# Mixing stage of a two-block transformer kernel: PSUM halves in turn, weights split earlier, first gate products ahead of the barrier, inner values split by chunk

## The edit

- TensorE writes the blocks of the mixing in turn to `psG` and `psA`, and waits for the end of the block before the last one instead of the last one. In each block it makes the first gate product and the `w_attn_out` product, both from slot 0, before it waits for slot 1.
- ScalarE and VectorE split slot 0 of the next block's weights before the logarithm of the gates, not behind the sigmoid.
- TensorE signals the barrier and doesn't wait for it; both gate products of block 0 come between that signal and its wait for the 12 split chunks.
- Inner chunks 0 and 1 of `X_m` are split during the last block's sigmoid, chunks 2 to 6 before the second slot of `w_o`, and chunk 7 behind it. The first `w_o` product waits for each chunk by itself.

```diff
-        over()
+        phases += 1
+        pe.drain().then_inc(s_phase, 1)
-        def mix(m, first=False):
+        def mix(m, ps, wait=True, first=False):
+            gate = lambda s: product(0, s, 0, xhi[:, :, META:], xlo[:, :, META:], SEQ, bank=s, ps=ps)
             pe.wait_ge(w_split[0], use("c_mix", m, 0) + 1)
+            if wait:
+                pe.wait_ge(x_end, m - 1)
+            gate(0)
+            if first:
+                pe.wait_ge(w_split[1], use("c_mix", m, 1) + 1)
+                gate(1)
+                pe.wait_ge(x_lo, 12)
+            product(0, 0, KC, X_ah, X_al, SEQ, ks=4, bank=2, ps=ps)
             if not first:
-                pe.wait_ge(x_end, m)
-            product(0, 0, 0, xhi[:, :, META:], xlo[:, :, META:], SEQ, bank=0)
-            product(0, 0, KC, X_ah, X_al, SEQ, ks=4, bank=2)
-            pe.wait_ge(w_split[1], use("c_mix", m, 1) + 1)
-            product(0, 1, 0, xhi[:, :, META:], xlo[:, :, META:], SEQ, bank=1)
-            product(0, 1, KC, X_hh, X_hl, SEQ, bank=3)
-        pe.wait_ge(x_lo, 12)
-        mix(0, True)
-        repeat(pe, 1, 8, mix)
-        pe.wait_ge(x_lo, 12 + KC)
+                pe.wait_ge(w_split[1], use("c_mix", m, 1) + 1)
+                gate(1)
+            product(0, 1, KC, X_hh, X_hl, SEQ, bank=3, ps=ps)
+        def two_mixes(i):
+            mix(2 * i, psG)
+            mix(2 * i + 1, psA)
+        mix(0, psG, wait=False, first=True)
+        mix(1, psA, wait=False)
+        repeat(pe, 1, 4, two_mixes)
# project: the first product of w_o, chunk by chunk
+                    if ready is not None and 2 * b + j == 0:
+                        product_by_chunks(0, s, 0, xh, xl, tok, ready=ready, low=x_lo)
# ScalarE
+        def inner_high(c):
+            act.wait_ge(x_end, c + 1)
+            act.activation(xhi[:, c, META:], X_m[:, c, :], ACT.Copy).then_inc(x_hi, 1)
+        def mix(m, ps, first=False, nxt=None):
-            act.wait_ge(g_done, G0 + g + 3)
-            if not isinstance(m, int) or m:
+            if first:
+                act.wait_ge(g_done, G0 + g + 2)
+            else:
+                high(nxt or "c_mix", b, 0, g + 2)
+                act.wait_ge(g_done, G0 + g + 3)
                 act.wait_ge(x_end, m)
-            softplus_log(X_t[:, :, :], psG[:, 0:2, :]).then_inc(x_l, 1)
+            softplus_log(X_t[:, :, :], ps[:, 0:2, :]).then_inc(x_l, 1)
+            if first:
+                high("c_mix", b, 0, g + 3)
+            if nxt:
+                for c in range(2):
+                    inner_high(c)
             act.wait_ge(x_m, m + 1)
             act.activation(X_t[:, :, :], X_t[:, :, :], ACT.Exp).then_inc(x_s, 1)
-            high(nxt or "c_mix", b, 0, g + 2)
+            if nxt:
+                for c in range(2, KC - 1):
+                    inner_high(c)
             high(nxt or "c_mix", b, 1, g + 4)
# VectorE, in the same order
+        def inner_low(c):
+            dve.wait_ge(x_hi, 12 + c + 1)
+            dve.tensor_tensor(xlo[:, c, META:], X_m[:, c, :], xhi[:, c, META:].bitcast(F32), ALU.subtract).then_inc(x_lo, 1)
+        def mix(m, ps, first=False, nxt=None):
+            if not first:
+                low(nxt or "c_mix", b, 0)
             dve.wait_ge(x_l, m + 1)
...
-            low(nxt or "c_mix", b, 0)
+            if nxt:
+                for c in range(2, KC - 1):
+                    inner_low(c)
             low(nxt or "c_mix", b, 1)
```

More of the change, by code:

```diff
@@ L497, in _, with product @@
         phases = 0
-        def product(par, wslot, k0, xh, xl, tok, ks=KC, bank=None, ready=None, free=None):
+        def product(par, wslot, k0, xh, xl, tok, ks=KC, bank=None, ready=None, free=None, ps=psG):
             if ready is not None:
@@ L505, in product @@
             for b, (lo, hi) in enumerate(halves):
-                out = place(par)[:, b, 0:hi - lo] if bank is None else psG[:, bank + b, 0:hi - lo]
+                out = place(par)[:, b, 0:hi - lo] if bank is None else ps[:, bank + b, 0:hi - lo]
                 for k in range(ks):
@@ L512, in product, with product_by_chunks @@
             mm.then_inc(g_done, 1)
-        def product_by_chunks(par, wslot, k0, xh, xl, tok, ready=None, free=None):
+        def product_by_chunks(par, wslot, k0, xh, xl, tok, ready=None, free=None, low=n_lo):
             halves = [(0, tok)] if tok <= 512 else [(0, tok // 2), (tok // 2, tok)]
@@ L518, in product_by_chunks @@
                 if ready is not None:
-                    pe.wait_ge(n_lo, ready + k + 1)
+                    pe.wait_ge(low, ready + k + 1)
                 wt = slice((k0 + k) * P, (k0 + k + 1) * P)
@@ L672, in _, with project @@
         pair(3, 1, more=False)
-        def project(name, tok, r0, xh, xl, between=None):
+        def project(name, tok, r0, xh, xl, between=None, ready=None):
             for b in range(4):
@@ L683, in project @@
                         pe.wait_ge(r_add, r0 + 2 * b + j - 1)
-                    product(j, s, j * KC, xh, xl, tok)
+                    if ready is not None and 2 * b + j == 0:
+                        product_by_chunks(0, s, 0, xh, xl, tok, ready=ready, low=x_lo)
+                    else:
+                        product(j, s, j * KC, xh, xl, tok)
                     if between and 2 * b + j:
@@ L1151, in turn_tokens @@
             mm.then_inc(e_tr, 1)
-        project("c_o", SEQ, 272, xhi[:, :, META:], xlo[:, :, META:], between=route)
+        project("c_o", SEQ, 272, xhi[:, :, META:], xlo[:, :, META:], between=route, ready=12)
         route(KC - 1)
@@ L1711, in _ @@
             act.activation(dst, src, ACT.Copy).then_inc(x_hi, 1)
-        def mix(m, nxt=None):
+        def inner_high(c):
+            act.wait_ge(x_end, c + 1)
+            act.activation(xhi[:, c, META:], X_m[:, c, :], ACT.Copy).then_inc(x_hi, 1)
+        def mix(m, ps, first=False, nxt=None):
             own.body(m, 2)
@@ L1716, in mix, with two_mixes @@
             b = 0 if nxt else m + 1
-            act.wait_ge(g_done, G0 + g + 3)
-            if not isinstance(m, int) or m:
-                act.wait_ge(x_end, m)
-            softplus_log(X_t[:, :, :], psG[:, 0:2, :]).then_inc(x_l, 1)
+            if first:
+                act.wait_ge(g_done, G0 + g + 2)
+            else:
+                high(nxt or "c_mix", b, 0, g + 2)
+                act.wait_ge(g_done, G0 + g + 3)
+                act.wait_ge(x_end, m)
+            softplus_log(X_t[:, :, :], ps[:, 0:2, :]).then_inc(x_l, 1)
[4 more added lines that the diff above has]
+                    inner_high(c)
             act.wait_ge(x_m, m + 1)
             act.activation(X_t[:, :, :], X_t[:, :, :], ACT.Exp).then_inc(x_s, 1)
-            high(nxt or "c_mix", b, 0, g + 2)
+            if nxt:
+                for c in range(2, KC - 1):
+                    inner_high(c)
             high(nxt or "c_mix", b, 1, g + 4)
-        mix(0)
-        repeat(act, 1, 7, mix)
-        mix(7, "c_o")
+        def two_mixes(i):
+            mix(2 * i, psG)
+            mix(2 * i + 1, psA)
+        mix(0, psG, first=True)
+        mix(1, psA)
+        repeat(act, 1, 3, two_mixes)
+        mix(6, psG)
+        mix(7, psA, nxt="c_o")
         own.end(8)
[L1730 to L1733, removed]
+        inner_high(KC - 1)
         GX = GC + 76
@@ L2421, in _, with two_mixes @@
             dve.tensor_tensor(lo_, src, hi_.bitcast(F32), ALU.subtract).then_inc(x_lo, 1)
-        def mix(m, nxt=None):
+        def inner_low(c):
+            dve.wait_ge(x_hi, 12 + c + 1)
+            dve.tensor_tensor(xlo[:, c, META:], X_m[:, c, :], xhi[:, c, META:].bitcast(F32), ALU.subtract).then_inc(x_lo, 1)
+        def mix(m, ps, first=False, nxt=None):
             own.body(m, 1)
             b = 0 if nxt else m + 1
+            if not first:
+                low(nxt or "c_mix", b, 0)
             dve.wait_ge(x_l, m + 1)
-            dve.scalar_tensor_tensor(out=X_t[:, :, :], in0=psG[:, 0:2, :], scalar=0.0, in1=X_t[:, :, :],
+            dve.scalar_tensor_tensor(out=X_t[:, :, :], in0=ps[:, 0:2, :], scalar=0.0, in1=X_t[:, :, :],
                                      op0=ALU.min, op1=ALU.subtract).then_inc(x_m, 1)
+            if first:
+                low("c_mix", b, 0)
+            if nxt:
+                for c in range(2):
+                    inner_low(c)
             dve.wait_ge(g_done, G0 + GC + 44 + 4 * m + 4)
             dve.wait_ge(x_s, m + 1)
-            own.done(dve.tensor_tensor(X_t[:, :, :], X_t[:, :, :], psG[:, 2:4, :], ALU.mult))
+            own.done(dve.tensor_tensor(X_t[:, :, :], X_t[:, :, :], ps[:, 2:4, :], ALU.mult))
             dst = X_m[:, bass.ds(m, 1), :].rearrange("p a n -> p (a n)")
             dve.tensor_tensor(dst, X_t[:, 0, :], X_t[:, 1, :], ALU.add).then_inc(x_end, 1)
-            low(nxt or "c_mix", b, 0)
+            if nxt:
+                for c in range(2, KC - 1):
+                    inner_low(c)
             low(nxt or "c_mix", b, 1)
-        repeat(dve, 0, 7, mix)
-        mix(7, "c_o")
+        def two_mixes(i):
+            mix(2 * i, psG)
```

(10 more changed lines are left out.)

## What the kernel has to compute

```python
y_a = o_a.reshape(B, L, ATT_WIDTH) @ w_attn_out[layer]        # 512 wide inner
y_h = o_h.reshape(B, L, HGRN_WIDTH).astype(x.dtype) @ w_hgrn_out[layer]   # 1024 wide inner
mixed = jax.nn.sigmoid(gate_a) * y_a + jax.nn.sigmoid(gate_h) * y_h
h = h + mixed @ w_o[layer]
```

## The kernel as it stood

| what | value |
|---|---|
| time, median of 3 runs | 2981.73 us (2981.59 to 2986.43) |
| the profiled execution's own time, and its span | 2988.53 us, 2986.9 us |
| TensorE busy, share of the span | 2681.5 us, 90% |
| VectorE, ScalarE busy | 1376.7 us (46%), 917.3 us (31%) |
| mean granted TensorE clock | 0.929 |
| stretch 2166.50 to 2192.00 (one mixing block): TensorE busy, granted clock | 21.62 of 25.50 us, 0.87 |
| stretch 2345.00 to 2375.00 (product with `w_o`): TensorE busy, granted clock | 30.00 of 30.00 us, 1.00 |
| stretch 1350.00 to 1450.00: TensorE busy, granted clock | 100.00 of 100.00 us, 1.00 |
| start to start of 512-column matmuls, first 11 after a pause at the head of the stage | 0.43 us |

### Its profile

The page is one execution under the profiler, slowest core; times in us unless marked ns, Lnnn a source line. Parts: engine busy times, 40 slices in busy tenths (PEclk is TensorE's granted clock), DMA queues, the critical chain, the costliest instruction groups (busy, mean ns, idle before and its releaser), DMA issues. The chain is left out here.

```text
span 2986.9 us, 42430 instructions
## 1 busy us (share of the span) xinstructions
PE 2681.5 (90%) x17186; PEld 2116.3 (71%) x17186; DVE 1376.7 (46%) x2227; ACT 917.3 (31%) x1395; POOL 60.7 (2%) x168
## 2 busy tenths in 40 slices
PE   7999989999996997799999798999688879999994
PEld 6888879999975885578887677888566645454441
DVE  4222225555586776555555556888422332121112
ACT  3333333222243444322223344555222311111111
POOL 0101000000000000000000000000000000000001
PEclk9999989999998996899999898999789989999996
DMA  2010112222221010122222110111122359999995
GB/s 106 34 36 28 43 40 86 85 98 87 96 71 39 33 43 29 56 89 104 89 97 72 43 45 29 70 56 53 50 74 77 144 231 423 423 422 423 423 423 197
DMA packets 55972, 378.25 MB, mean 127 GB/s; under 512 B 6448, under 2 KB 6464, under 8 KB 13888
## 3 DMA queue, kind: packets, MB, share of 16 engines
q1 hardware_dynamic: 51552, 361.10, 31.3%
q0 software_dynamic: 4320, 15.73, 1.4%
HBM read 365.80 MB, written 11.01 MB: 126 GB/s over the span
## 5 line engine op out<-in xcount | busy, mean ns | idle before, releaser
L509 PE MATMUL psG<-xhi,whi 128*128 128x264 f32 (+1 forms) x1352 | 465.5, 344 | 54.6 <-DVE wlo L1802 27.1
L510 PE MATMUL psG<-xlo,whi 128*128 128x264 f32 (+1 forms) x1352 | 455.0, 337 | 0.0
L511 PE MATMUL psG<-xhi,wlo 128*128 128x264 f32 (+1 forms) x1352 | 452.7, 335 | 0.0
L1802 DVE TENSOR_TENSOR wlo<-raw,whi 128x2048 fp32r<-128x2048 f32 (+2 forms) x144 | 311.5, 2169 | 82.9 <-ACT whi L1267 82.4
L1267 ACT ACTIVATE whi<-raw 128x2048 fp32r<-128x2048 f32 (+2 forms) x144 | 259.8, 1809 | 264.3 <-PE psG L511 142.3
L509 PEld LDWEIGHTS psG<-xhi,whi 128*128 128x128 f32 x1352 | 269.4, 199 | 96.8 <-DVE wlo L1802 30.2
L510 PEld LDWEIGHTS psG<-xlo,whi 128*128 128x128 f32 x1352 | 269.4, 199 | 22.9 <-issue 1.4
L511 PEld LDWEIGHTS psG<-xhi,wlo 128*128 128x128 f32 x1352 | 268.5, 199 | 22.6
L2593 DVE SCALAR_TENSOR_TENSOR E_s<-psA,E_l 128x512 f32<-128x512 f32 x17 | 11.8, 692 | 371.1 <-ACT E_l L1553 371.1
L1202 PE MATMUL psA<-E_rawF,E_xg 128*64 128x512 f32 x816 | 178.0, 592 | 0.8 <-DVE E_xg L2572 0.8
L1947 DVE TENSOR_TENSOR h<-h,psG 128x512 f32<-128x512 f32 (+1 forms) x152 | 102.2, 691 | 103.2 <-PE psG L511 102.6
(11 more groups left out here) (444 smaller groups left out, 5231.9 us busy)
## 6 DMA issues: line engine op xcount, KB each, us to landing
E_rawF<-in_w_moe SPq DMA_DIRECT2D x102, 1024.0 KB, 21.1
E_rawB<-in_w_moe SPq DMA_DIRECT2D x68, 1024.0 KB, 17.9
raw<-in_w_mlp SPq DMA_DIRECT2D x64, 1024.0 KB, 4.8
E_rawD<-in_w_moe SPq DMA_DIRECT2D x34, 1024.0 KB, 24.5
raw<-in_w_c_h SPq DMA_DIRECT2D x16, 1024.0 KB, 4.9
y_rows<-E_y POOLq DMA_DIRECT2D x17, 512.0 KB, 7.9
raw<-in_w_a_qkv SPq DMA_DIRECT2D x8, 1024.0 KB, 4.9
raw<-in_w_b_kv SPq DMA_DIRECT2D x8, 1024.0 KB, 4.8
```

The source lines that it names most:

```text
L509: pe.matmul(out, whi[:, wslot, wt], xh[:, k, lo:hi], start=(k == 0), stop=False)
L510: pe.matmul(out, whi[:, wslot, wt], xl[:, k, lo:hi], start=False, stop=False)
L511: mm = pe.matmul(out, wlo[:, wslot, wt], xh[:, k, lo:hi], start=False, stop=(k == ks - 1))
L1802: dve.tensor_tensor(wlo[:, s, 0:tiles * P], raw[:, s, 0:tiles * P], whi[:, s, 0:tiles * P].bitcast(F32), ALU.subtract).then_inc(w_split[s], 1)
```

## On the chip

Faster: a run takes 2.3% less time than it did.

The changed kernel takes 2917.05 us (median of 4 runs, 2907.46 to 2923.34) against 2982.77 us before (median of 4 runs, 2981.59 to 2986.43). The ratio is 0.9771, 95% interval 0.9753 to 0.9788: 65.7 us, 2.2%, faster.

The account below looks back on a forecast made before the run. TensorE's matmuls were taken to bound the mixing, stopped at every block. Savings of 41 (blocks), 14 (barrier) and 10 us (end) sum to 65, less about 2 for loop turns: 2919 us predicted, range 2908 to 2932.

Parts of the forecast that it names:

- Blocks: Between the mixing's blocks: nothing should stop TensorE, 19.6 us a block instead of 25.5, 41 us saved in all.
- The spare time: Within a mixing block: ScalarE and VectorE have about 15 us of work, slot 1 ready some 4 us ahead of need.
- Clock: In the mixing's blocks: granted clock stays at 1.00 without a pause, as in other stretches, giving 19.6 us a block.
- The way to the other side: Mixing: unbroken matmuls hold the clock low, 36 us a block instead of 25.5, about 3000 us or more; chance slower 0.02.
- Barrier: At the barrier before block 0: 48 gate matmuls fit into TensorE's 13.94 us standstill, 13.7 us saved.
- End: Last mixing matmul to first w_o product's end: about 9 us instead of 19 with chunks awaited singly, 10 us saved.
- Turns of the loop over the blocks: In the block loop: turns that the old wait hid take back about 2 us of the 65 us saved.
- Router and experts: Stage behind the mixing: starts earlier by as much and keeps its length, as its loads start with the mixing's end.

## Looking back

### Why the prediction was right

The main cause: TensorE, which sets the time of the mixing, no longer stops between its eight blocks, because at the end of each it now has both a free half of PSUM and split weights. From block 0's last matmul to block 7's it took 178.5 us before and 136.6 after. Of the 41.9 us, 28.3 are the seven waits themselves (each restart came 4.28 us behind the last start, where 0.23 is the pace), and the remaining 13.6 us are matmuls that no longer start 0.43 us apart (the first 0.59) at the low granted clock behind each wait. After the change a block takes 19.52 us, 84 starts at 0.232, with a granted clock of 1.00.

- **Blocks, forecast 41 us from a free PSUM half and weights split earlier: 41.9 measured.** Neither part gives the whole alone. With PSUM in turn and the weights split in the old place the stretch took 178.2 us, as before, because TensorE still waited 3.88 us for VectorE's low part. With the weights split early and one half of PSUM it took 161.7 us, because TensorE then waited for the multiply and add of the block just made. The wait for the weights taken away shows the wait for PSUM, which ends 1.7 us earlier; only both gone give a pause of nothing. The spare time was as forecast too: ScalarE and VectorE together were busy 15.1 us in a block (15 forecast), and the low part of slot 1 was ready 3.9 us ahead of need (4 forecast).
- **Clock, forecast at full level with no pause: so it was.** The way to the other side, the low level throughout the long unbroken run, did not come: 1.00 over 136.5 us. Its price, given as about 3000 us or more, comes to some 3032 us by its own terms: seven blocks at 36 us in place of 25.5, less the other 24 us. Before, each of the seven waits was followed by a restart at 0.43 us. The Trainium skill's page "TensorE: Matmul & The Clock Gate", section "HAM oscillation — how this bites in real kernels", tells of a kernel that waits for data in every tile and therefore starts every tile at the low clock; the trace before agrees, seven times in seven.
- **Barrier, forecast 13.7 us: 13.4 measured.** TensorE now makes 48 gate matmuls while it would stand at the barrier and behind it, and they fit into the wait as forecast. Only 4 of them started slowly and not 12, which bought nothing: the splitting of the chunks set the restart, 16.0 us behind the start of the last sum both before and after. With the barrier waited for again, but the gate products still ahead of the wait for the chunks, block 0 ended 5.7 us later, so the order of the products gives the larger part, 7.7 us.
- **End, forecast 10 us less to the end of the first `w_o` product: 10.4 less to the first residual measured.** The split of chunk 7, the last input of that product, came 8.3 us behind the last mixing matmul, and the first residual began 9.3 us behind it. With all chunks awaited, as before, but the first slot of `w_o` split early, it was 18.0 us, so the split by chunk gives 8.7 us.
- **Turns of the loop over the blocks, forecast to take back 2 us: they took nothing.** This term was mis-sized; without it the forecast sum is 65 us. All seven periods after the change are 19.51 or 19.52 us, whether a loop turn falls into them or not.
- **Router and experts, forecast at the same length: 642.4 us before, 643.0 after.** So the whole gain reaches the end of the kernel. The reason given, that the experts' loads start with the end of the mixing, is not what carried the gain at the end: the loads are issued 7.6 us behind the last mixing matmul before and 8.4 after, while the first residual comes 10.4 us closer to it. They lost 11.2 us of their lead over the residual, and the stretch kept its length. With the chunks split together again the loads came 12.5 us ahead of the residual, and that stretch took 642.2 us. The loads had that much room, which the forecast did not work out.

The three stretches sum to 65.75 us and the medians differ by 65.7. That they agree so closely is luck, as the changed kernel's four runs spread over 16 us and each stretch comes from one execution. The profiled executions differ by 73.3 us; 8.2 us of that lie ahead of the changed code, and a kernel that differed from the changed one only behind that point came there at 2113.5 us instead of 2100.4.

### What to carry to other kernels

When the bounding engine stops once per tile, list all the things that it needs for the next tile (a free PSUM half, each slot of weights) with the times at which they come. Taking away only the last one shortens the wait by no more than the distance to the last but one (here 1.7 us a block), and taking away another one gains nothing (here 0.3 us in seven blocks). Price the pause with what the clock takes behind it, here 4.05 us of waiting and 1.9 us of slow matmuls per block. With the weights alone made early, the stretch fell by 16.8 us: 11.7 us of waiting and 5.1 us of slow matmuls. At a barrier, look for work of the bounding engine whose inputs are there already; here 7.7 of the 13.4 us came from its place in the order and not from passing the barrier. And where a stage starts earlier, look at the lead of the loads that the next one needs.

### What the runs showed of the hardware that had not been expected

- Where TensorE stood for some 3.9 us, it always restarted with starts 0.43 us apart, for about 7 or about 12 of them in turn (periods of 25.05 and 26.1 us alternate before). With the weights split early and one half of PSUM it stood for 2.1 to 2.3 us between blocks. There it restarted at the high clock in six blocks of seven; the clock fell within the next 1 to 5 matmuls in four of them and not at all in two, and was low at once in the seventh: 16.6 us of waits and 8.5 us of slow matmuls. A pause of 2.42 us in block 0 of that kernel was followed by a fall 3 matmuls later. Three pauses of 1.32 to 1.57 us in the changed kernel left the clock alone. One of 1.65 us, with slot 0 split in its old place, did so too, and one of 1.79 us, with all chunks awaited at the end, was followed by a fall 4 matmuls later, which cost block 0 1.6 us. The Trainium skill's page "TensorE: Matmul & The Clock Gate", section "A second HAM failure mode: psum-queue depth-cycling", tells of short idle times between groups of matmuls that make the clock swing; the runs with pauses near 2 us agree. Going through the two halves of PSUM in turn without a pause did not make it swing here: 1.00 over 136.5 us.
- Executions of the same code differ by up to 14 us over the first 2100 us, more than two of the four parts tested here are worth. By landmarks, a block's period without a pause repeats within 0.01 us, while the medians come from runs that spread over 4 to 16 us. Why the first 2100 us differ was not looked into.
